# Expert stage: a run's first block number summed in a register instead of loaded from SBUF

**Profiler page.** One profiled execution on the slowest core, in us unless ns is written; L12 is line 12 of the kernel. 1 busy time (PEld: TensorE's weight loads), 2 busy tenths in 40 slices (PEclk: granted clock), 3 DMA queues, 4 the chain that ended last, 5 costly groups with the idle time before them and its releaser, 6 DMA issues.

```text
span 2288.7 us, 80384 instructions
## 1 busy us (share of the span) xinstructions
PE 2191.4 (96%) x31685; PEld 1495.7 (65%) x31685; DVE 1062.5 (46%) x3551; ACT 332.9 (15%) x919; POOL 853.0 (37%) x1660
## 2 busy tenths in 40 slices
PE   6999989999899899999999999999999999999995
PEld 3777776666544466777766777767777667776573
DVE  2464238776356444444444444444444444444444
ACT  0000008777311000000000000000000000000002
POOL 2010005654224543434343434343444434444333
PEclk9999999999999999999999999999999999999998
DMA  9531042000326787676768585867969988989995
GB/s 317 192 138 58 3 141 64 1 2 1 117 83 223 286 296 246 205 280 205 272 208 309 175 316 169 325 229 266 352 230 376 377 293 303 385 289 395 397 389 201
DMA packets 177600, 521.83 MB, mean 228 GB/s; under 512 B 28232, under 2 KB 57296, under 8 KB 177360
## 3 DMA queue, kind: packets, MB, share of 16 engines
q1 hardware_dynamic: 143472, 479.09, 55.3%
q0 software_dynamic: 33360, 39.96, 8.3%
q10 hardware_dynamic: 592, 0.53, 0.1%
HBM read 486.08 MB, written 33.34 MB: 227 GB/s over the span
## 4 chain that ended last, share of the span: by engine, by line
PE 62%; DMA 7%; issue 1%; POOL 1%; DVE 1%; SPq 1%; POOLq 0%; ACT 0%; DVEq 0%; ACTq 0%
PE psum L1703 39%; PE psum L1715 19%; PE psum L1259 4%; DMA w_ring<-in_w_gate_up 4%; DMA w_ring<-in_w_down 1%; POOL slot_list L1214 0%; DVE x L1399 0%; DMA x<-x_rows 0%; DMA x_gathered<-h_rows,scalars_i 0%; PE psum L1268 0%; DMA token<-k_pairs 0%; SPq L1583 0%; SPq L1145 0%; DMA x_rows<-y_out,scalars_i 0%; DMA slot_list<-pairs,slot 0%
## 5 line engine op out<-in xcount | busy, mean ns | idle before, releaser
L1703 PE MATMUL psum<-w_ring,xT 128*32 128x320 f32 (+1 forms) x18304 | 1018.2, 379 | 20.0 <-issue 14.1
L1703 PEld LDWEIGHTS psum<-w_ring,xT 128*32 128x32 f32 x18304 | 692.2, 110 | 339.7 <-issue 33.9
L1715 PE MATMUL psum<-w_ring,actT 128*32 128x256 f32 x9152 | 527.5, 381 | 5.8 <-DMA w_ring<-in_w_down 4.2
L1715 PEld LDWEIGHTS psum<-w_ring,actT 128*32 128x32 f32 x9152 | 347.5, 110 | 140.9 <-DMA w_ring<-in_w_down 6.5
L1644 POOL TENSOR_TENSOR scalars<-scalars 128x1 f32<-128x1 f32 x575 | 109.7, 191 | 709.1 <-DVE xT L1777 588.5
L1763 DVE TENSOR_TENSOR glu<-psum,expert_bias 128x160 f32<-128x160 f32 (+1 forms) x286 | 83.2, 291 | 497.6 <-PE psum L1703 497.6
L1757 ACT ACTIVATE glu<-glu 128x160 f32<-128x160 f32 (+1 forms) x286 | 88.7, 310 | 1423.3 <-DVE glu L1765 1423.3
L1661 POOL DMA_INDIRECT x_rows<-y_out,scalars_i x142 | 228.1, 1607 | 46.1 <-issue 45.8
L783 POOL TENSOR_SCALAR scores<-scores,coef 128x64 f32<-128x64 f32 (+5 forms) x128 | 134.4, 1066 | 135.9 <-DVE coef L992 135.9
L1652 POOL DMA_INDIRECT x_gathered<-h_rows,scalars_i x144 | 153.7, 1067 | 81.3 <-issue 79.3
L1785 DVE TENSOR_TENSOR psum<-psum,expert_bias 128x256 f32<-128x256 f32 x143 | 61.8, 432 | 228.1 <-PE psum L1715 228.1
(11 more groups left out here) (249 smaller groups left out, 1919.0 us busy)
## 6 DMA issues: line engine op xcount, KB each, us to landing
w_ring<-in_w_gate_up SPq DMA_DIRECT2D x128, 1280.0 KB, 12.1
w_ring<-in_w_down SPq DMA_DIRECT2D x128, 1024.0 KB, 9.6
w_ring<-in_w_gate_up SPq DMA_DIRECT2D x128, 768.0 KB, 8.8
ada_then_cmp_in<-in_w_ada SPq DMA_DIRECT2D x16, 1024.0 KB, 6.5
ada<-in_w_ada SPq DMA_DIRECT2D x8, 1024.0 KB, 5.3
xt<-in_x SPq DMA_DIRECT2D x8, 512.0 KB, 6.9
w_uv_then_w_out<-in_w_in SPq DMA_DIRECT2D x4, 1024.0 KB, 10.5
x_rows_in<-in_x SPq DMA_DIRECT2D x8, 512.0 KB, 4.2
```

Source lines behind the costliest of these rows:

```text
L1703: last = nc.tensor.matmul(psU[h][j * BLK:(j + 1) * BLK, :], xT[:, k, :], w[:, j], start=(k == 0), stop=(k == KD - 1))
L1715: last = nc.tensor.matmul(psO[m * BLK:(m + 1) * BLK, :], actT[h][:, i, :], w[:, m * Q:(m + 1) * Q], start=(k == 0), stop=(k == KD - 1))
```

**Timings so far.**

- median of 3 runs: 2294.17 us (2293.0 to 2294.45)
- span of the profiled execution: 2288.7 us
- TensorE matmul busy: 2191.4 us (96%)
- VectorE busy: 1062.5 us (46%)
- GpSimd busy: 853.0 us (37%)
- ScalarE busy: 332.9 us (15%)
- L1703, gate and up products: 1018.2 us in 18304 matmuls
- L1715, down products: 527.5 us in 9152 matmuls
- mean granted TensorE clock: 0.986

**Computes.**

```python
hf = h.reshape(T, D_)
logits = (hf @ w_router + b_router).astype(jnp.float32)
top_logits, top_idx = lax.top_k(logits, TOP_K)
wts = jax.nn.softmax(top_logits, axis=-1)
...
def expert_block(args):
    xb, e = args
    gu = xb @ w_gu[e] + b_gu[e]
    x_glu = jnp.minimum(gu[:, 0::2], SWIGLU_LIMIT)
    x_lin = jnp.clip(gu[:, 1::2], -SWIGLU_LIMIT, SWIGLU_LIMIT)
    act = x_glu * jax.nn.sigmoid(SWIGLU_ALPHA * x_glu) * (x_lin + 1.0)
    return act @ w_dn[e] + b_dn[e]
...
y = yd[dest] * w_sorted[:, None].astype(h.dtype)
out = jnp.zeros((T, D_), h.dtype).at[tok_sorted].add(y)
```

**Change tried.** On TensorE, ScalarE and VectorE the first block of a run is no longer loaded. The first run starts at block 2 (`FIRST`), a constant, as before. Behind each run's loop but the last the number of blocks is added to a register that the engine keeps over all runs, and a copy of it (`snap`) is the next run's first block. The number of blocks is still loaded, once for each run. GpSimd and SyncE still load both.

```diff
+    at_block = {}
+
+    def behind(eng, g, first, many):
+
+        if g + 1 == N_SEGMENTS:
+            return None
+        if g == 0:
+            at_block[eng.engine] = eng.alloc_register("first_block")
+            eng.reg_mov(at_block[eng.engine], first)
+        at = at_block[eng.engine]
+        eng.reg_add(at, at, many)
+        return eng.snap(at, min_val=g + 1 + FIRST, max_val=MAX_BLOCKS - 1)
...
 def expert_products(pe, parts):
+    b = FIRST
     for g, (e, part) in enumerate(SEGMENTS):
-        b = parts.first_of(pe, g)
         many = parts.many_of(pe, g)
         with pe.Fori(0, many) as i:
             n = b + i
...
             parts.down_both(pe, e, n)
+        b = parts.behind(pe, g, b, many)
...
 def expert_activations(act, parts):
     parts.load_bias(act, 1)
+    b = FIRST
     for g in range(N_SEGMENTS):
-        b = parts.first_of(act, g)
         many = parts.many_of(act, g)
         with act.Fori(0, many) as i:
             parts.activations(act, b + i)
+        b = parts.behind(act, g, b, many)
...
 def expert_gates(dve, parts):
+    b = FIRST
     for g in range(N_SEGMENTS):
-        b = parts.first_of(dve, g)
         many = parts.many_of(dve, g)
...
             parts.weigh(dve, n, at)
+        b = parts.behind(dve, g, b, many)
```

More of the change, by code:

```diff
@@ L1795, in expert_parts @@
         gather, add_rows, take_first_rows, take_rows, load_next, up, down_both)
-    parts.spread_bias = spread_bias
+    parts.spread_bias, parts.behind = spread_bias, behind
     parts.load_bias, parts.load_gate, parts.activations, parts.gates, parts.transpose_x, parts.weigh, parts.quarter, parts.s_c = (
```

**Estimate beforehand.** The prediction took TensorE to bound the expert stage: about 36 changes of run at 0.28 us give 10 us, less about 1 us for late VectorE, so 2294.2 - 9 = 2285 us, with a range of 2278 to 2293.

**After the run.** Faster: a run takes 0.78% less time than it did.

The changed kernel takes 2274.51 us (median of 4 runs, 2272.7 to 2276.51) beside 2294.31 us for the kernel before in the same comparison (2293.0 to 2294.68). The ratio is 0.9922, with a 95% interval of 0.991 to 0.9934: 19.8 us or 0.8% faster. The forecast was 2285 us with a range of 2278 to 2293, so the direction was right and the gain was about twice what it said.

What follows compares the result with a forecast made beforehand.

Steps and rivals of the forecast that it cites:

- TensorE is the bound, and a change of run costs it 0.57 us: Expert stage: TensorE bounds it; the block step over a change of run takes 10.92 us, inside a run 10.35 us.
- One load less gives 0.28 us at a change of run: TensorE's sequencer before each run: one of two serial register loads removed gives 0.2 to 0.4 us, taken as 0.28 us.
- The sum and the copy cost 0.05 to 0.1 us: Behind each run's loop: the added add and register copy cost 0.05 to 0.1 us.
- The loads of VectorE and ScalarE give nothing: Both engines lose a load too, but seldom end a wait of TensorE, so nothing is added for them.
- VectorE, late at a few expert changes, takes back about 1 us: At a few expert changes VectorE will be late, which takes about 1 us off the gain.
- The stretch where the weight stream sets the pace gives nothing: From 2029 to about 2134 us the chain runs through weight loads; three changes of run there give nothing.
- The sum: Whole kernel: about 36 changes of run give 10 us, less about 1 us for VectorE, so 9 us.
- The way to a slower kernel: Loop exit costs all 0.57 us, loads hidden; add and copy lengthen gaps 0.1 to 0.2 us: 2300 us; slower 0.07.
- The rival held more likely: TensorE's two loads before a run overlap; time stays within 4 us of before; chance of within 0.2% is 0.21.

**Why the prediction was wrong about the size.**

**The main cause.** Each of the 39 changes of run cost TensorE 0.56 us (10.92 us from block to block instead of 10.36 us), because its sequencer had two checked loads of 0.65 us each to work through, and the matmuls already handed over lasted only about long enough to cover the first. Most of the second lay open. Taking one load away closed the whole gap: the step is 10.38 us and the 14.1 us of waits for "issue" (idle time of TensorE in which it waited for no other engine) are gone. 39 times 0.54 us is 21 us, of which about 5 us came back in longer steps elsewhere, most of it in waits for weights. With the change on TensorE alone the kernel took 2274.9 us, as with the whole change (2274.5 us). With one unused load put back it took 2294.1 us; the kernel before took 2291.3 us beside these two, and 2294.3 us beside the whole change.

**TensorE is the bound, and a change of run costs it 0.57 us.** Right: the median over all 39 is 0.56 us.

**One load less gives 0.28 us at a change of run. This is the step that failed.** It gives 0.54 us. Two errors lie in it.

- The first is the price of a load. The prediction took 0.46 us from SyncE, from the start of the load to the end of the comparison behind it. The assertion and the times between instructions belong to it too. From one load's start to the next, TensorE's records show 0.65 us. The chain of waits of the kernel before showed that 0.46 us was too little: on SyncE the load starts at 2026.20 and the next line's work only at 2026.77, 0.57 us later.

```profile
2026.20 0.27 SPq L1583
2026.51 0.15 SPq L1583
2026.77 0.04 SPq L1608
```

- The second is how the hidden part was shared out. The prediction spread the 0.57 us over both loads and took about half. But as long as TensorE still has queued work, what its sequencer does costs nothing, and beyond that point each bit costs its full time. From the branch that ends a run's loop to the first weight load of the next run, some 1.14 us were covered. The kernel before took 1.70 us for it, 0.56 us too much, the changed kernel 1.15 us. All that was taken away came off the open part. What one load less gives is therefore its full price less the added work, 0.65 - 0.10 = 0.55 us, as long as the gap is that long, and here it just was.

By its own price of 0.46 us, taken whole, the prediction would have had 0.36 to 0.41 us. So the sharing accounts for about 0.1 us of the 0.26 us missed, and the price of a load for the rest.

**The sum and the copy cost 0.05 to 0.1 us.** Right, at the upper end, though the prediction had no row for it: 0.10 us. That is the difference between two kernels that both load twice on TensorE, with and without the sum (11.02 and 10.92 us).

**The loads of VectorE and ScalarE give nothing.** Right. VectorE's waits for "issue" ahead of the bias shuffle fell from 34.1 to 16.2 us, but with these two engines changed and TensorE as before the kernel took 2289.96 us beside 2291.25 us, a ratio of 0.9995 (0.9984 to 1.0006).

**VectorE, late at a few expert changes, takes back about 1 us.** Less than that shows. From 700 to 2250 us TensorE's waits for what VectorE writes in the expert stage (`xT` and `actT`) went from 5.4 to 5.9 us in the profiled executions.

**The stretch where the weight stream sets the pace gives nothing.** Right in kind, with a slip in the count: the prediction took three changes of run in it, and the trace has four. The chain of waits of the changed kernel from 2005 to 2130 us:

```profile
2011.50 1.11 PE psum L1716 x16
...
2016.36 16.65 DMA w_ring<-in_w_gate_up
...
2110.98 10.41 DMA w_ring<-in_w_down
```

In the kernel before this stretch runs from 2029 to 2134 us, 13 us later. In the profiled execution of the changed kernel the last block before it starts 12.9 us earlier than in the kernel before, and the second block behind it 12.8 us earlier. So the 2.2 us won at those four changes went into waits for down weights, nearly all at two blocks. Two more such waits of 1.2 and 0.8 us appeared earlier, which the prediction did not have; this one is near 1729 us:

```profile
1729.57 1.07 PE L1728 MATMUL psum<-w_ring,actT 128*32 128x256 f32 x16 [1.24 <-DMA w_ring<-in_w_down]
```

**The sum.** The prediction had 36 changes at 0.28 us, 10 us, less 1 us. From the first block of the second run to the last block of all, the profiled executions took 1438.3 us before and 1421.5 us after, 16.8 us less. The 38 changes in it give 22.0 us: 20.5 us at 0.54 us each, 1.1 us at one change where a wait of 1.5 us went too, and the rest in single steps. About 5.2 us came back in longer steps inside runs, some 4.7 us of it at the four blocks that wait for weights. Ahead of this stretch the profiled execution of the changed kernel had fallen 2.2 us behind, 1.3 us of it before the first expert block, where the two kernels are the same.

The timed gain is 19.8 us in the comparison of 4 runs each. Beside the kernel with TensorE alone changed, the kernel before had a median of 2291.25 us over 25 runs instead of 2294.31 us, and the gain is 16.3 us. So the size of the gain is known to about 3 us, 16 to 20 us, and the account by steps lies in that range. Both are above the 9 us forecast.

The single long wait is open. The kernel before, that with only VectorE and ScalarE changed and that with an unchecked load more have one of 1.2 to 1.5 us; the kernel with a checked load more has none over 0.6 us. No run took it apart.

**The way to a slower kernel**, a loop exit that costs everything while loads run hidden, is out: with the loop's exit unchanged and one load gone, the gap closed. **The rival held more likely**, that the two loads overlap and the time stays within 4 us, is out too: in TensorE's records the second load starts only 0.65 us behind the first, when the first one's check is through.

**What to carry to other kernels.**

A small piece of control work on the busiest engine was free here as long as the engine still had queued work, and cost its full time beyond that. So find the gap, look at how long the queued work lasts, and value an item taken away at its whole price up to the size of the gap; do not take a share of it. Measure the gap by the step from block to block, as the idle time shown can be too small (0.35 us of 0.56 us here). Price a register load from its start to the start of what follows, bounds check included. The same saving on engines that wait for the bound engine gave nothing clear of noise here (2289.96 beside 2291.25 us).

**What the runs showed of the hardware.**

- A register load from SBUF with its check holds TensorE's sequencer for 0.65 us: 0.36 us for the load (0.30 us of it in its own record) and 0.29 us for the check. An add and a copy together take 0.10 us (one record of 0.037 us).
- At a loop's end TensorE's sequencer is ahead of its array: 16 weight loads and 20 matmul records start after the branch, the last weight load 0.79 us behind it. The work queued covers about 1.14 us from the branch to the next run's first weight load: with 1.15, 1.61, 1.70 and 1.80 us for it in four kernels, the step from block to block was 10.38, 10.84, 10.92 and 11.02 us, beside 10.36 us inside a run. The Trainium skill, "Perfetto Trace Analysis", section "Sequencer Loop", says that the sequencer pushes engine instructions into a queue and starts executing control instructions in its own microcode. The records agree: while the first load's 0.65 us pass in the sequencer, the matmuls go on without a gap.
